# A hybrid decoder step on one core: the turns of X in unit 14 split around two decay products, and a VectorE tile ahead of a split

## The edit

TensorE, unit 14: the wait for the last tile of X stood ahead of all eight transposes. Now six transposes (three tiles into t0, three into t1) stand behind the wait for the last but one tile, then come the two decays, then the wait for the last tile and its two transposes, which raise the `full` semaphores of t0 and t1. Unit 15: its four transposes are written out without a wait of their own on `xc_ready`, and the decays of units 15 to 17 are as they were.

VectorE, unit 13: the second split of the unit, which stood between the taps and the tile, now stands behind the tile.

```diff
@@ -704,27 +704,33 @@
                                 last = mm(YO.t[0:w, c * P:c * P + w], XC[:, 0, c * P:c * P + w], XC[:, 1, c * P:c * P + w],
                                           start=True, stop=True)
                             last.then_inc(YO.full, 1)
-                        if k in (14, 15):
-
+                        if k == 14:
+
+                            wait(xc_ready, it(L, g, 6, 4) + 2)
+                            use(T0, 3)
+                            use(T1, 3)
+                            for c, bk in enumerate((T0, T1)):
+                                for i in range(3):
+                                    tr(bk.t[:, i * P:i * P + P], XC[:, 2 + i, c * P:c * P + P], ID)
+                            wait(tg_ready, it(L, g))
+                            wait(ac_lo, L + 1)
+                            decay(0)
+                            decay(1)
                             wait(xc_ready, it(L, g, 6, 5) + 2)
-                            for c in (0, 1) if k == 14 else (2,):
-                                bk, n = ((T0, 3), (T1, 3), (T0, 4))[c]
-                                w = P if c < 2 else NSM
-                                use(bk, n)
-                                for i in range(4):
-                                    last = tr(bk.t[0:w, i * P:i * P + P], XC[:, 2 + i, c * P:c * P + w], ID)
-                                last.then_inc(bk.full, 1)
+                            for c, bk in enumerate((T0, T1)):
+                                tr(bk.t[:, 3 * P:4 * P], XC[:, 5, c * P:c * P + P], ID).then_inc(bk.full, 1)
                         if k == 15:
+                            use(T0, 4)
+                            for i in range(4):
+                                last = tr(T0.t[0:NSM, i * P:i * P + P], XC[:, 2 + i, NPR:T], ID)
+                            last.then_inc(T0.full, 1)
 
                             wait(xt_ready, it(L, g, 3, 1))
                             wait(bt_ready, it(L, g))
                             use(T1, 4)
                             mm(T1.t[:, :], BT[:, 0, :], XW[:, 0, :], start=True, stop=True).then_inc(T1.full, 1)
                             sample_y()
-                        if 14 <= k < 18:
-                            if k == 14:
-                                wait(tg_ready, it(L, g))
-                                wait(ac_lo, L + 1)
+                        if 15 <= k < 18:
                             decay(2 * (k - 14))
                             decay(2 * (k - 14) + 1)
                         if 16 <= k < 20:
@@ -1501,7 +1507,8 @@
                                 if j < 3:
                                     dve.drain()
                             last.then_inc(conv_sum, 1)
-                        split_lo(2 * gunit(L, g, k) + 5)
+                        if k != 13:
+                            split_lo(2 * gunit(L, g, k) + 5)
                         if k < 2 and g > 0:
                             late_states(g - 1, k)
                         if k in (3, 4):
@@ -1555,6 +1562,8 @@
                             stt(smp(XC[:, t, NPR:T]), ths, 1.0, ss, ALU.add, ALU.mult).then_inc(th_used, 1)
                             dve.drain()
                             ts(XC[:, t, :], XC[:, t, :], 0.5, None, ALU.mult).then_inc(xc_ready, 1)
+                            if k == 13:
+                                split_lo(2 * gunit(L, g, k) + 5)
                         if k == 10:
                             for a, (bk, n) in enumerate(((T1, 2), (A0, 3))):
                                 dve.wait_ge(bk.full, bk.in_grp(L, g, n))
```

## The program it belongs to

```python
xbc_c, conv_buf_new = _causal_dwconv(xbc, conv_buf, conv_w)
xbc_c = jax.nn.silu(xbc_c + conv_b)
xs = xbc_c[..., :SSD_WIDTH].reshape(b, L, SSD_HEADS, SSD_HEAD_DIM)
...
a_cum = jnp.cumsum(dtc * a.reshape(G, R), axis=2)
seg = a_cum[:, :, :, None] - a_cum[:, :, None, :]
decay = jnp.exp(jnp.where(causal, seg, -jnp.inf))
cb = jnp.einsum('bclgn,bcsgn->bclsg', cc, bc)
m = cb[..., None] * decay * dtc[:, :, None]
y_diag = jnp.einsum('bclsgr,bcsgrp->bclgrp', m, xc)
w_state = jnp.exp(a_cum[:, :, -1:] - a_cum) * dtc
st = jnp.einsum('bcsgn,bcsgr,bcsgrp->bcgrpn', bc, w_state, xc)
```

## Where the time went without the edit

| what | value |
|---|---|
| device time, median of 3 runs (lowest, highest) | 2083.15 us (2082.86, 2083.2) |
| profiled execution, first to last instruction (span) | 2078.8 us |
| TensorE busy | 2032.7 us, 98% of the span |
| VectorE busy | 1387.3 us, 67% |
| ScalarE busy | 1083.2 us, 52% |
| GpSimd busy | 69.6 us, 3% |
| mean granted TensorE clock | 0.997 of full speed |
| moved over HBM | 366.5 MB, 176 GB/s over the span |

### Its profile

The page is one execution under the profiler, slowest core; times in us unless marked ns, Lnnn a source line. Parts: engine busy times, 40 slices in busy tenths (PEclk is TensorE's granted clock), DMA queues, the critical chain, the costliest instruction groups (busy, mean ns, idle before and its releaser), DMA issues.

```text
span 2078.8 us, 39278 instructions
## 1 busy us (share of the span) xinstructions
PE 2032.7 (98%) x15582; PEld 1968.9 (95%) x15582; DVE 1387.3 (67%) x2339; ACT 1083.2 (52%) x2151; POOL 69.6 (3%) x156
## 2 busy tenths in 40 slices
PE   6999999999999999999989999999999999999999
PEld 6999999999999999999989999999999999999999
DVE  7566866866776864447575668668678668544574
ACT  6556456456555643355465555564564566333543
POOL 1001000000000000000000100000000000000000
PEclk9999999999999999999999999999999999999999
DMA  5555654564564465556635536536545544655564
GB/s 187 178 189 176 207 184 135 191 199 142 163 218 149 138 215 186 178 173 200 195 125 167 185 126 212 188 131 211 184 134 191 197 144 137 226 178 179 168 203 136
DMA packets 117831, 365.30 MB, mean 176 GB/s; under 512 B 28320, under 2 KB 32240, under 8 KB 116496
## 3 DMA queue, kind: packets, MB, share of 16 engines
q1 hardware_dynamic: 110560, 335.43, 49.3%
q10 hardware_dynamic: 6048, 24.41, 3.1%
q0 software_dynamic: 1040, 2.95, 0.4%
HBM read 334.50 MB, written 32.01 MB: 176 GB/s over the span
## 4 chain that ended last, share of the span: by engine, by line
PE 90%; DVE 6%; ACT 1%; DVEq 1%; DMA 1%; issue 1%; ACTq 0%; SPq 0%
PE main L492 27%; PE main L494 26%; PE main L493 26%; DVE wlo L1245 1%; PE yb L623 1%; DVE conv_sum L1499 1%; DVE h_lo L1245 1%; PE yo L638 1%; PE yo L627 1%; PE t L715 1%; DVEq L1671 1%; DVE y_or_x L1673 1%; PE a L613 0%; DVE mix L1670 0%; PE a L691 0%
## 5 line engine op out<-in xcount | busy, mean ns | idle before, releaser
L492 PE MATMUL main<-h_hi,whi 128*128 128x288 f32 x3888 | 1163.9, 299 | 19.9 <-DVE h_lo L1245 13.4
L493 PE MATMUL main<-h_lo,whi 128*128 128x288 f32 x3888 | 1148.9, 295 | 0.0
L494 PE MATMUL main<-h_hi,wlo 128*128 128x288 f32 x3888 | 1145.4, 295 | 0.0
L1245 DVE TENSOR_TENSOR wlo<-raw,whi 128x1024 fp32r<-128x1024 f32 x568 | 691.3, 1222 | 344.7 <-ACT whi L838 331.0
L492 PEld LDWEIGHTS main<-h_hi,whi 128*128 128x128 f32 x3888 | 730.7, 188 | 35.5 <-issue 25.6
L838 ACT ACTIVATE whi<-raw 128x1024 fp32r<-128x1024 f32 x568 | 579.0, 1054 | 314.4 <-DMA raw<-wts 169.8
L493 PEld LDWEIGHTS main<-h_lo,whi 128*128 128x128 f32 x3888 | 732.1, 188 | 3.5 <-issue 1.9
L494 PEld LDWEIGHTS main<-h_hi,wlo 128*128 128x128 f32 x3888 | 733.6, 189 | 0.0
L1499 DVE SCALAR_TENSOR_TENSOR conv_sum<-conv_in,gpar_sb,conv_sum 128x312 f32<-128x312 f32 x144 | 90.2, 626 | 113.6 <-ACT conv_sum L1016 105.5
L492 PE MATMUL main<-yssd_hi,whi 128*128 128x288 f32 x512 | 151.8, 296 | 2.7 <-DVE yssd_lo L1245 2.7
L494 PE MATMUL main<-yssd_hi,wlo 128*128 128x288 f32 x512 | 151.6, 296 | 0.0
(11 more groups left out here) (282 smaller groups left out, 1845.8 us busy)
## 6 DMA issues: line engine op xcount, KB each, us to landing
raw<-wts SPq DMA_DIRECT2D x568, 512.0 KB, 3.6
work<-s_t SPq DMA_DIRECT2D x32, 512.0 KB, 5.4
ssm_s<-work ACTq DMA_DIRECT2D x8, 2048.0 KB, 8.4
y_or_x<-xs SPq DMA_DIRECT2D x16, 288.0 KB, 4.3
xs<-y_or_x ACTq DMA_DIRECT2D x6, 576.0 KB, 5.6
y_or_x<-x SPq DMA_DIRECT2D x4, 576.0 KB, 5.7
xs<-y_or_x POOLq DMA_DIRECT2D x4, 576.0 KB, 5.8
work<-kc_t SPq DMA_DIRECT2D x8, 256.0 KB, 3.9
```

The lines of the kernel that those rows point to most:

```text
L492: mm(out, w_hi, x_hi_, start=start, stop=False)
L493: mm(out, w_hi, x_lo_, start=False, stop=False)
L494: return mm(out, w_lo, x_hi_, start=False, stop=stop)
L1245: return tt(dst, raw, hi.bitcast(F32), ALU.subtract)
```

## A guess before measuring

TensorE, busy for 98% of the span, was taken to bound the kernel. Eight groups at 0.47 - 0.09 = 0.38 us give 3.0 us, so 2083.15 - 3.0 = 2080.1 us; own range 2079.4 to 2080.9, wider 2078.7 to 2082.5.

## Timing with the edit

The kernel needs nearly the same time, 0.17% less.

| | before | changed |
|---|---|---|
| device time, median of 14 runs | 2082.96 us | 2079.28 us |
| lowest, highest | 2081.88, 2086.35 | 2077.32, 2081.23 |
| ratio, 95% interval | | 0.9983 [0.9975, 0.9990] |

The change makes the kernel 3.7 us faster, 0.17%. The interval excludes no change. The forecast was 3.0 us.

The account below looks back on a forecast made before the run.

Parts of the forecast that it names:

- The stall and its end: TensorE between units 14 and 15: transposes wait for VectorE's last tile, 0.47 us in each of eight groups; new order removes it.
- Idle column or starts: Two measures of TensorE's whole stall: 2.4 us by the idle column, 3.8 us by the starts; the starts were chosen.
- The price of going from a transpose to the short format: TensorE, projection directly behind a float32 transpose: 0.09 us, paid twice in the new order, once within the decays' 0.35.
- price from a decay to a transpose: TensorE, last two transposes directly behind the decays: between 0 and 0.10 us, taken as 0.
- The sum: TensorE's gain per group: 0.47 - 0.09 = 0.38 us; over eight groups 3.0 us, between 2.2 and 3.8.
- The waits that TensorE has later, at the layers' ends: TensorE's later waits were said to be for work that itself follows TensorE, so expected to keep their lengths.
- VectorE's lateness: VectorE from the second split after the tile: 0.62 us late, caught up by unit 15's gate; slower rival's chance 0.05.
- GpSimd didn't come into its way: GpSimd's product could lie over VectorE's tile, making it 1.5 us later, no gain; 0.02 of the lost gain's chance.
- The span: Profiled span of the whole kernel: from 2078.8 us to 2075.8; the median of runs lies 4.3 above the span.
- The chance of 0.84 for less than 0.2%: Whole kernel's time staying within 0.2% of before, about 4.2 us: 0.84; faster beyond that 0.12, slower 0.04.

Follow-up runs that it names:

- e2: VectorE's part of the change alone against the kernel before, TensorE keeping its old order: 2078.87 us, ratio 0.9982.
- e6: TensorE's part alone, plus the transfer queue's wait and key loads moved behind unit 2's weight loads, against the kernel before: 2077.63 us, ratio 0.9975.
- e1: TensorE's part of the change alone against the kernel before, VectorE keeping its old order: 2078.29 us, ratio 0.9979.
- e7: TensorE's part alone, with VectorE's tile of unit 13 delayed behind both splits, against the kernel before: 2084.43 us, ratio 1.0008.
- e3: Changed kernel plus the transfer queue's wait and key loads moved behind unit 2's weight loads: 2077.20 us, ratio 0.9975 to the kernel before.

## Review

### Why the prediction was right, and where it wasn't

- **The stall and its end.** Right in kind: TensorE is the bound, the wait went, the split order hides it alone. Its size was put at 0.47 us by the distance of the starts. It is 0.51 to 0.52. What was missed is that the first transpose after the wait is slow too: the trace before gives transposes of L715 270 / 272 / 332 ns (lowest, median, highest), the changed kernel's none above 274. Eight of them in a row span 1.10 us after a wait and 1.04 without one (e2).
- **Idle column or starts.** The Trainium skill ("Perfetto Trace Analysis", section Tensor Engine Instruction) has the end of a matmul worked out and not observed, and the prediction went by the starts for that reason. The runs agree: the idle column gave 0.30 us for a stall whose end was worth 0.51.
- **The price of going from a transpose to the short format, 0.09 us.** This step was wrong; it costs nothing. I saw 0.22 us from the first projection matmul to its follower and compared it with 0.13. The row ahead of it, which I left out, shows why. Before, after unit 7:

```profile
276.81 0.82 PE L594 MATMUL a<-cst,work 128*128 128x128 f32 x6
```

  The six transposes end at 277.63 and each is shown with 0.27 us, so the last starts at 277.36, and the projection matmul at 277.38, only 0.02 to 0.03 us behind it. The border takes 0.03 + 0.22 = 0.25 us for two instructions, and a transpose and a matmul that follow others in a row take 0.11 + 0.13 = 0.24. The follower wasn't late; the first one was early. Nor was there any price from a decay to a transpose (0.35 us for the two decays in either order).
- **The sum.** 0.38 us for each group should have been 0.51, and 3.0 us should have been 4.1: the price of 0.09 that isn't there, and 0.06 for the slow transpose that was left out. The whole stall, which I had put at 3.8 at most, was the right end of the range to stand on.
- **"The waits that TensorE has later, at the layers' ends, are for work that itself follows TensorE; so I expect them to keep their lengths."** The first half holds, the second doesn't follow from it. The wait for yssd_lo at the first layer's end was 1.4 us before, 1.9 and 1.8 in the two profiles of the changed kernel, 1.8 in e6 and 1.4 in e1. And at a group's start a new wait came for a norm that hangs on a weight load behind a stored state. It follows TensorE only through transfers, and the time from the load's issue to its rounding was anything from 4.4 to 6.3 us in the six profiles of that order. The prediction took it as fixed and didn't look at places that were only just in time, 0.2 to 0.6 us. The profiled execution of the changed kernel gives back 2.0 us at group starts; but e7, which wins nothing, waits there too, so a gain taken back by the change isn't shown.
- **VectorE's lateness.** Right: 0.62 us late behind the tile (the gate of unit 14 ends at 329.23, with TensorE itself 0.38 earlier), 0.31 us left at unit 15's gate against 0.4 reckoned, no wait in unit 15. The tile was 1.04 us ahead of its use, 1.1 reckoned. GpSimd didn't come into its way.
- **The span.** 2075.8 us was forecast and 2079.4 profiled. That the median of before lies 4.3 us above a span is not "what surrounds the instructions in a run": all runs with a span on record, of either kernel, lie 1.8 us above their own. The remaining 2.5 us are the distance between the traced execution of before and a common one. The other 13 spans of the changed kernel run from 2075.5 to 2079.2.

So the mechanism was right, and the sum was 1.1 us short by two terms of one place. The medians bear out 4.1 us better than 3.0: the full change measured 3.7 and 4.4 us, TensorE's part alone 4.2, VectorE's part alone 3.6. The interval of the first comparison, 2.1 to 5.2 us, holds both numbers, so that 3.7 lies so near 3.0 is in part luck. The chance of 0.84 for less than 0.2% fell on the right side, but with the real 0.51 us for each group the forecast would have stood at 0.2% itself.

### What to carry to other kernels

- Where a matmul engine waits a few tenths of a microsecond for another engine's result, work that doesn't need it can be put ahead, and hides the wait up to its own length. Making the result earlier does the same; one of the two is enough, and the second edit should be chosen for another wait.
- Look for what is only just in time, not only for what is late: here a buffer that came free 0.2 to 0.6 us before its use never stood in the list of waits, and was late in other executions because the transfer behind it took longer.
- Before such a wait is blamed on a change, look at a kernel that doesn't have the gain. One trace of each kernel can't tell what the change did from what that execution did; here the trace of before was faster than 57 other runs of it, and that of the changed kernel the slowest of 14.
- A wait in a queue of transfers delays everything behind it in that queue. Moving it past two weight loads gave the lowest median of all (e3, 2077.20 us, 0.9975 of before), though its interval overlaps with that of the changed kernel.

### What the runs showed of the hardware

- The start of a matmul can lie early: the first short-format matmul behind a float32 transpose starts 0.03 us behind it and its own follower 0.22 behind it. Single distances across a border mislead; the sum over the border doesn't.
- A transpose that had to wait takes 0.06 us more until the next one starts: eight in a row span 1.10 us behind a wait and 1.04 without one.
- From the issue of one weight load of 128x1024 float32 numbers to its rounding it took 4.4 to 6.3 us, at the same three places of six profiles.
- Two profiles show TensorE at 1.2 GHz for some 3.4 us at 732 to 736 us, 1.2 and 1.4 us behind the end of a wait of 1.9 and 1.8 us; e6, with nearly the same waits, doesn't show it. It cost 1.5 us in each, as much as three of the eight stalls.
